# ScalarE's order in an attention step: the copy of the odd bank of turned probabilities ahead of the newest exponential

### What does this kernel compute?

```python
def hybrid_mixer(h, positions, w_in, g_q, w_uq, g_kv, w_ukv, sinks, w_o):
    proj = h @ w_in
    c_q, c_kv, k_rope, q_s, k_s, v_s = jnp.split(proj, ...)
    y_mla = mla_attention(c_q, c_kv, k_rope, positions, g_q, w_uq, g_kv, w_ukv)   # 8 heads, block-causal
    y_swa = swa_sink_attention(q_s, k_s, v_s, sinks)                              # 8 heads, window of 128
    return jnp.concatenate([y_mla, y_swa], axis=-1) @ w_o

# inside mla_attention, per block of 128 queries (end = keys seen so far)
    p = softmax(where(mask, s * scale, -inf), axis=-1)
    out = einsum('bhqk,bkhd->bqhd', p, v[:, :end])
```

### Which lines change?

In ScalarE's loop over the steps, the call that copies the odd bank of unit t-2 is moved ahead of the call that takes the exponential of unit t. Nothing else is different.

```diff
             for t in range(len(UNITS) + 3):
+                if 0 <= t - 2 < len(UNITS):
+                    evac_odd(UNITS[t - 2])
                 if t < len(UNITS):
                     softmax(UNITS[t])
-                if 0 <= t - 2 < len(UNITS):
-                    evac_odd(UNITS[t - 2])
                 if t >= 3 and UNITS[t - 3] in LAST_OF_TILE:
                     actq.wait_ge(ri_full, result_no(UNITS[t - 3]) + 1)
                     nc.scalar.copy(spread[:, :], psN[:, :]).then_inc(spread_ready, 1)
```

### What did one profiled run look like?

One profiled execution on the slowest core, in us unless ns is written; L12 is line 12 of the kernel. 1 busy time (PEld: TensorE's weight loads), 2 busy tenths in 40 slices (PEclk: granted clock), 3 DMA queues, 4 the chain that ended last, 5 costly groups with the idle time before them and its releaser, 6 DMA issues.

```text
span 1537.8 us, 21871 instructions
## 1 busy us (share of the span) xinstructions
PE 1258.8 (82%) x7520; PEld 709.8 (46%) x7521; DVE 499.3 (32%) x907; ACT 295.1 (19%) x739; POOL 195.8 (13%) x208
## 2 busy tenths in 40 slices
PE   2999998989999999999983799799797686997700
PEld 1545556667665476666662333244233232333300
DVE  3270034565655233333337111123021121111157
ACT  0112125444444011111120011011111111110100
POOL 1050100000000000000100211011111111110058
PEclk9999999999999999999995799899898897998855
DMA  9321012000003400001085189999999999999372
GB/s 342 114 96 55 0 37 41 1 1 1 1 1 97 178 1 14 28 28 36 20 301 232 58 322 409 400 359 385 364 384 409 381 398 366 383 383 359 111 290 97
DMA packets 88605, 287.71 MB, mean 187 GB/s; under 512 B 16256, under 2 KB 18688, under 8 KB 87424
## 3 DMA queue, kind: packets, MB, share of 16 engines
q1 hardware_dynamic: 74048, 265.76, 45.6%
q0 software_dynamic: 9504, 16.80, 3.0%
q10 hardware_dynamic: 4896, 2.71, 0.6%
HBM read 271.34 MB, written 29.88 MB: 196 GB/s over the span
## 4 chain that ended last, share of the span: by engine, by line
PE 75%; issue 8%; DVE 6%; DMA 3%; ACT 3%; POOL 2%; ACTq 2%; SPq 0%; POOLq 0%; DVEq 0%
PE psS L1615 12%; PE psS L1465 11%; PE psS L1301 7%; PE psS L1676 6%; PE psS L1594 5%; PE psM L1527 4%; PE psS L1356 3%; PE psS L1659 2%; PE psS L1607 2%; PE psT L1577 2%; DMA w_gu<-in_w_gate_up 2%; PE psT L1387 2%; PE psT L1231 2%; PE psM L1413 2%; PE psS L1343 1%
## 5 line engine op out<-in xcount | busy, mean ns | idle before, releaser
L1615 PE MATMUL psS<-w_gu,xgT 128*64 128x512 f32 x832 | 196.7, 623 | 29.2 <-issue 29.1
L523 POOL TENSOR_TENSOR rstd<-var,neghalf 128x1 f32<-128x1 f32 x32 | 46.5, 1453 | 677.2 <-DVE var L850 677.2
L1615 PEld LDWEIGHTS psS<-w_gu,xgT 128*64 128x64 f32 x832 | 61.6, 143 | 148.8 <-issue 148.8
L1465 PE MATMUL psS<-w_o,yT 128*128 128x512 f32 x256 | 115.0, 605 | 3.7 <-DMA w_o<-in_w_o 3.7
L1301 PE MATMUL psS<-hT,w_in_sb 128*128 128x512 f32 x256 | 113.5, 605 | 1.5 <-ACT hT L651 1.5
L1676 PE MATMUL psS<-w_dn,actT 128*64 128x512 f32 x416 | 95.2, 599 | 0.7 <-issue 0.7
L1594 PE MATMUL psS<-w_gu,xgT 128*32 128x256 f32 x1152 | 79.2, 433 | 19.9 <-issue 18.0
L1301 PEld LDWEIGHTS psS<-hT,w_in_sb 128*128 128x128 f32 x256 | 49.4, 194 | 62.9 <-issue 60.9
L1465 PEld LDWEIGHTS psS<-w_o,yT 128*128 128x128 f32 x256 | 48.9, 195 | 61.2 <-issue 61.1
L1387 PE MATMUL psT<-ident,prob 128*128 128x128 f32 (+1 forms) x408 | 60.0, 280 | 15.8 <-ACT probT L734 10.7
L1356 PE MATMUL psS<-kcat,qcat 128*128 128x512 f32 (+3 forms) x192 | 72.8, 506 | 0.0
(11 more groups left out here) (299 smaller groups left out, 1685.4 us busy)
## 6 DMA issues: line engine op xcount, KB each, us to landing
w_gu<-in_w_gate_up SPq DMA_DIRECT2D x66, 2048.0 KB, 24.5
w_dn<-in_w_down SPq DMA_DIRECT2D x33, 2048.0 KB, 19.7
h_scratch<-hring SPq DMA_DIRECT2D x16, 512.0 KB, 3.1
pair<-expert_rows_scratch SPq DMA_DIRECT2D x8, 1024.0 KB, 13.2
hring<-h_scratch SPq DMA_DIRECT2D x12, 512.0 KB, 3.6
hring<-in_x SPq DMA_DIRECT2D x8, 512.0 KB, 8.9
w_in_sb<-in_w_in SPq DMA_DIRECT2D x1, 2560.0 KB, 25.0
w_mk_sb<-in_w_mk SPq DMA_DIRECT2D x1, 2048.0 KB, 15.8
```

The costliest lines, as they stand in the source:

```text
L523: nc.gpsimd.tensor_tensor(rstd[:, n:n + 1], var[:, n:n + 1], neghalf[:, 0:1], ALU.pow).then_inc(rstd_ready, 1)
L1465: ins = mm(bank(4 + c), stationary(k), weights(k, slice(c * 512, (c + 1) * 512)), start=(k == 0), stop=(k == steps - 1))
L1615: ins = mm(bank(2 + c)[c * HALF_P:(c + 1) * HALF_P, :], xgT[s][:, k, 0:HALF_P], w_gu[w][:, k, c * 512:(c + 1) * 512], start=(k == 0), stop ...
```

### How fast was the old version?

| what | before |
|---|---|
| median of 3 runs (lowest to highest) | 1537.44 us (1537.41 to 1541.56) |
| the profiled execution's own time | 1539.6 us |
| its span in the profile | 1537.8 us |
| TensorE busy | 1258.8 us (82%) |
| VectorE busy | 499.3 us (32%) |
| ScalarE busy | 295.1 us (19%) |
| 244 to 503 us (attention): TensorE / VectorE / ScalarE busy | 237.52 / 145.09 / 120.36 us of 259 |
| granted TensorE clock there, in five stretches | 0.91, 0.93, 1.00, 1.00, 1.00 |

### What was expected?

The prediction took TensorE as the engine with least slack in attention, its transposes idle 10.7 us for ScalarE's copies. Winning back a third gave 1537.4 - 7 = 1530 us, range 1523 to 1538 us.

### Faster or slower?

Faster: a run takes 1.4% less time than it did.

The kernel after took 1515.64 us (median of 4 runs, 1512.35 to 1517.86) against 1537.43 us (4 runs, 1532.17 to 1541.56) before. The ratio is 0.9858 with a 95% interval of 0.9823 to 0.9894, so 1.1 to 1.8% faster. The forecast was 1530 us, range 1523 to 1538: the right side, but 21.8 us gained where 7 were expected.

A forecast was written before the change was run, and what follows sets the result against it.

The forecast's parts named there:

- The mechanism: ScalarE's step in attention: the copy runs inside the wait for the maximum, the exponential starts unchanged, the bank frees 1.8 us earlier.
- The prediction's way to a slower end: Small tiles: exponentials waiting for transposes and copy cost about 10 us, giving 1547 us; slower by over 0.3% had chance 0.07.
- What lies on the path is the 10.7 us of TensorE idle time.: Attention stage: TensorE's transposes wait 10.7 us, 16 times, for ScalarE's odd-bank copies; this was the time to win back.
- I take back a third of 10.7 us: Attention stage: VectorE's even-bank copy, already holding transposes 3.8 us, should bind next, so the gain was about 7 us.

### Why the prediction had the side right and a third of the size

**The main cause.** The kernel became 21.8 us faster (ratio 0.9858, 0.9823 to 0.9894) because ScalarE's copy of the odd bank no longer stands behind an exponential that waits for VectorE's maximum. TensorE sets the pace of the attention stage (238.34 us busy of 259.90). It lost 13.5 us less to idle time there, and its same 1812 matmuls took 11.3 us less busy time: in the early tiles they no longer run at half clock after long waits, and groups of transposes are no longer broken in two by a wait. The sum, 24.8 us, is the shortening of the stage; what follows took 1.5 us longer in the profiled execution.

**The mechanism held.** The prediction let the copy run inside the time that ScalarE spends waiting for the maximum, without delaying the exponential. It does: in a late step, of 1024 columns, the exponential starts 0.12 us after its maximum is ready, where it started 0.04 us after it. The prediction's way to a slower end, exponentials that come later and hold back scores, shows in the waits of TensorE's score matmuls for exponentials only as 0.5 us in all (0.2 us before). The gain of the stage reached the end of the kernel.

**First failed step: "What lies on the path is the 10.7 us of TensorE idle time."** The prediction took as the whole prize the time that TensorE's transposes waited for ScalarE's copy. That figure was one row of several. The view of who waited for that copy in the kernel before has more (who waited, total us, times; PEld is TensorE's weight load):

```profile
PEld psT L1387: 14.9, 18
PE psT L1387: 10.7, 16
PE psM L1413: 2.0, 3
PE psM L1419: 1.7, 3
```

The matmuls that weigh the values add 2.0 + 1.7 us, and 1.8 us more stood under "issue" ahead of the weighing of tile 1, a wait that ended with the same copy. That makes 16.2 us of idle time; with the waits for VectorE's copy growing by 2.6 us, 13.6 are left, and 13.5 were measured. A wait in the middle of a group also lengthens the group's busy time: eight transposes shown as 0.66 and 0.63 us around a wait take 1.04 us in one piece. In tiles 4 to 7, where the granted clock was 1.00 in both kernels, the transposes took 2.5 us less with their number unchanged (the 232 full-sized ones 34.5 us before, 32.1 after), out of some 3 us less for all matmuls.

**Second failed step: "I take back a third of 10.7 us".** The prediction expected the wait for VectorE's copy of the even bank to take its place and to eat a third of the prize. It did become the wait that ends last, but it grew only from 3.8 to 6.4 us: 2.6 of the 16.2 us, a sixth. With the new order in tiles 4 to 7 alone the projection behind attention started 11.2 us earlier and the kernel took 0.9946 (0.9925 to 0.9967) of the time before; 8.5 of these 11.2 us were won behind tile 3, where the granted clock had been 1.00 already.

**The step that was missing: TensorE's clock.** The prediction's sum put it at nothing, without a reason. The page before already had it: granted clock 0.91 and 0.93 in 244:300 and 300:350 us, 1.00 after that. I read these numbers into the table and not into the sum. The four longest stalls of tiles 1 to 3 (2.32 us; 1.82 us; 1.09 and 0.87 us in a pair; 0.86 and 1.08 us in a pair) were each followed by a few us at half the clock (1.2 of 2.4 GHz): behind the 1.82 us of waiting, scores took 2.92 instead of 1.56 us, at a granted clock of 0.50. The differences of nine such groups from their full-speed twins sum to 8.0 us before; after, one such stretch is left, 1.6 us. That gives 6.4 us for the clock. Putting spare matmuls into the old waits showed it apart from the waits: with ScalarE's copies as late as ever, scores behind the longest wait took 1.99 instead of 3.19 us, tile 3 ended 5.0 us earlier and the projection began 3.5 us earlier. The Trainium skill ("TensorE: Matmul & The Clock Gate", section "What's actually happening") says that "the default state is throttled, and activity releases the throttle". The traces agree as far as activity goes: at the same place the engine kept its clock with spare work and lost it without.

**Where the gain sits.** The attention stage is a list of 76 units of work over eight tiles of queries. The new order in the 28 units of tiles 0 to 3 alone won 15.1 us in the stage (ratio 0.9929, 0.9900 to 0.9958), in the 48 of tiles 4 to 7 11.2 us, and in the 16 steps with a sliding-window unit 10.5 us (ratio 0.9947, 0.9930 to 0.9965). So the steps of the early tiles and those with a window unit gain most.

**What stays open.** The split of the 11.3 us of busy time into clock (6.4 us) and broken groups (the remaining 4.9 us) comes from comparing rows whose ends are modelled. The clock's part was tested by runs; the other was not tried alone. Which waits cost the clock and which do not was not settled either: single waits of 0.79 and 0.66 us in the same tiles were not followed by slow matmuls.

### What carries over to other kernels?

When an engine serves a critical engine and also waits on a third, issue first the work whose input is already there, above all when it hands a buffer back to the critical engine. To price such a wait on TensorE, add up every instruction that follows the late copy, "issue" rows that end with it too, and look at the granted clock of that very stretch. Where it is below 1.00, look in the timeline for matmuls that run slower behind a wait than their twins elsewhere: there the wait is paid a second time.

### What did the runs show of the hardware?

- A wait can cost the clock or not at the same length. Ahead of the last but one weighing of tile 7, waits of 1.32 and 0.40 us left 32 matmuls at 1.97 us in the kernel before, and made them 3.50 us in the run with 8 spare matmuls in waits of tiles 1 to 3 and 10 at the start of the program. So the clock's cost in one place cannot be read from the wait there alone.
- Eighteen spare matmuls at the start of TensorE's program, where it waits for its first transfer, left everything from 244 us to the projection unchanged and made the kernel 1.0111 (1.0071 to 1.0151) of the time before, all of it behind the projection. The experts' stage there is a loop full of branches. TensorE's waits labelled "issue" in it grew from 97.6 to 104.1 us in the profiled execution, most of all those ahead of the gate and up matmuls in one form (L1594 before), from 18.0 to 25.8 us, while others shrank. Instruction transfers rose from 141 to 142 packets. That the loop's place in the program's memory is the cause fits this but was not tried. It has no part in the gain of the change, which leaves TensorE's program and the 141 packets as they were. A run that adds instructions needs a partner that adds as many elsewhere.
